# Chunked scan of a Mamba-2 layer: the running sums are spread over the partitions by transfers through DRAM in place of TensorE

## The chip, the cores and the metric

One core of a Trainium2 chip runs the whole program. The metric is the device time of one execution in microseconds (us). TensorE is called PE here, VectorE DVE, ScalarE ACT and GpSimd POOL; SP is the engine that issues the weight loads.

## The reference, cut to what matters

The program computes two transformer-like blocks in float32 on 256 rows of width 1024. The first layer is a Mamba-2 mixer, and only its scan is touched. In the reference it reads:

```python
a = da.astype(jnp.float32).reshape(b, c, CHUNK, g, r).transpose(0, 1, 3, 4, 2)
a_cs = jnp.cumsum(a, axis=-1)
decay_mat = jnp.exp(segsum(a))        # exp(cs[l] - cs[s]) for s <= l, else 0
cb = jnp.einsum("bclgn,bcsgn->bcgls", cc, bc)
y_diag = jnp.einsum("bcgls,bcgrls,bcsgrp->bclgrp", cb, decay_mat, xc)
```

There are 32 heads of 64 channels in 8 groups. Their steps `da` (256 rows by 32 heads) are summed along the rows. For each head a matrix of decays `exp(cs[l] - cs[s])` is multiplied elementwise with the group's scores `C.B`, and the product is applied to `x`. The kernel does it without the chunks of the reference, as one causal matrix of 256 by 256 per head. Only the upper part is kept, as 256 + 128 columns on 128 partitions.

## The kernel before

The weights come in units of 1 MB, in the fixed order `ORDER`. SP loads each into one of six ring slots. ACT rounds it to a high part (`split` in the ACT program, L489), DVE takes the difference as the low part (`split` in the DVE program, L2074), and PE multiplies with three products per tile (L1094 to L1096). Each engine's order is written out by hand, and all waits are semaphores. DVE's and ACT's `split(u)` for the unit used four places later stand in each stage's own program.

The scan works on 16 pairs of heads, `hp` = 0 to 15. The order on each engine is a loop over `hp`:

- **PE**: on odd pairs `scores` of the next group (L1291, L1292), then `running(hp + 2)`, half a weight unit of the gate projection (`z_half`, 24 matmuls at L1094 to L1096), `head_y(hp)` (L1307, L1308), and on even pairs from 4 `group_sums` (L1315). For pairs 12 to 15 `z_half` is over and `out_early` does tiles of the output projection after `head_y`.
- **DVE**: `decay_arg(hp + 2)` (L2175, L2176), `skip(hp)` (L2183), on odd pairs `y_low` (L2196) and `y_norm` (L2190), on even pairs a `split`.
- **ACT**: `decay(hp + 1)`, which is the exp in place in the buffer `dec` (L606), the roots, the silu of the gate with two table loads (`z_read`, L572, L618), squares, and on even pairs a `split`.
- **POOL**: multiplies `dec` by the scores in place (L2931), then `gated(hp - 1)`, which multiplies the result of `skip(hp - 1)` by the gate (L2925).

`dec` has three buffers, taken in turn. `running(hp)` spreads the running sums of a pair's two heads over all 128 partitions: the sums lie as rows in `csT`, as a high and a low part on 64 partitions, and a matmul with one broadcast column of the selector `pick` copies one of them to 128 partitions of a PSUM bank. `decay_arg` adds to it the negated running sum of each row (`ncs`) and the mask, from PSUM to `dec`:

```python
stt(dec[hp % 3][:, c, 0:T], o, ncs[:, n:n + 1], mask_neg, ALU.add, ALU.add)
last = stt(dec[hp % 3][:, c, T:T + P], o[:, P:T], ncs[:, 32 + n:33 + n], mask_neg[:, 0:P], ALU.add, ALU.add)
```

`skip(hp)` waits for `head_y(hp)`; `head_y(hp)` waits for POOL's product of pair `hp` (`m_ready`); POOL's product waits for the exp, and the exp for `decay_arg`. Ahead of the scan PE sums `da` by matmuls into PSUM (L1258 to L1264), ACT copies the sums to `csT` (L576), and DVE takes the low part (L2158) and scales `x` by `dt` in eight instructions (L2162).

Of the kernel before, what the change touches and what calls it, by code (L numbers as in the profile page):

```python
# [5 lines left out]
F32 = mybir.dt.float32  # L6
F32R = mybir.dt.float32r
ACT = mybir.ActivationFunctionType
# [3 lines left out]
P = 128  # L12
# [209 lines left out]
def build(nc, x, weights, small, consts, levels, onehot, cols, rows, ln_rows, rms_rows, b_mod, rel_bias, out):  # L222
    with ExitStack() as ctx:
        def mem(name, kib, shape, dt=F32):
            return nc.alloc_sbuf_tensor_at(name, shape, dt, offset=16512 + int(kib * 1024))
# [7 lines left out]
        h_dram = nc.dram_tensor("h_rows", (T, D), F32)  # L233

# [51 lines left out]
        dec = [mem(f"decay{b}", (96, 99, 130)[b], [P, 2, 384]) for b in range(3)]  # L286
# [193 lines left out]
        def _(act):  # L480
# [66 lines left out]
            A(small_hi[:, :], small_raw[:, :], ACT.Copy).then_inc(S["small_act"], 1)  # L547
            A(pick[0:32, :], const[0:32, 0:32], ACT.Copy)
            A(pick[32:64, :], const[32:64, 32:64], ACT.Copy).then_inc(S["small_act"], 1)
# [26 lines left out]
            A(csT[0:64, :], PS[0:64, 6, 0:T], ACT.Copy).then_inc(S["small_act"], 1)  # L576
# [31 lines left out]
            act.wait_ge(S["scan_init"], 4)  # L608
# [194 lines left out]
            act.wait_ge(S["scan_init"], 5)  # L803
# [84 lines left out]
            act.wait_ge(S["scan_init"], 5)  # L888
# [200 lines left out]
        def _(pe):  # L1089
# [171 lines left out]

            twice = da_twice.rearrange("p (t n) -> p t n", t=TT)
            mm(PS[0:64, 6, 0:T], twice[:, 0, :], triu_ones, start=True, stop=False)
            mm(PS[0:64, 6, P:T], twice[:, 1, :], triu, start=False, stop=True).then_inc(S["small_mm"], 1)  # L1264
# [73 lines left out]
            pe.wait_ge(S["scan_init"], 3)  # L1338
            running(0)
            running(1)  # L1340
            z_half(1, 1)
            for hp in range(PAIRS):
                if hp % 2 == 1 and hp < PAIRS - 1:
                    scores((hp + 1) // 2)
                if hp < PAIRS - 2:
                    running(hp + 2)
                if hp < 12:
                    z_half(2 + hp // 2, hp % 2)
                head_y(hp)
                if hp >= 12:  # L1350
                    out_early(hp - 12)
                if hp % 2 == 0 and hp >= 4:
                    group_sums((hp - 4) // 2)
# [711 lines left out]
        def _(dve):  # L2065
# [60 lines left out]
            for n in range(16):  # L2126
                dve.wait_ge(S["conv_first"], 2 * n + 2)
                for c in range(2):
                    for b in range(1, 4):
                        k = 4 * (2 * n + c) + 3 - b  # L2130
                        a = acc[n % 2][:, c, b:T]
                        last = stt(a, PS[:, n % 4, c * T:(c + 1) * T - b], cc["conv_w"][:, k:k + 1], a, ALU.mult,  # L2132
                                   ALU.add)
                        if not (c == 1 and b == 3):
                            step(last)
                last.then_inc(S["conv_done"], 1)
                if n == DT_AFTER + 3:
                    softplus(dt_all, 64, S["dt_exp"])
                    step(stt(da_all.rearrange("p (t n) -> p t n", t=TT), dt_all.rearrange("p (t n) -> p t n", t=TT),
                             -1.0, rr["a_log"].rearrange("p (o n) -> p o n", o=1).to_broadcast([P, TT, 32]), ALU.mult,  # L2140
                             ALU.mult))
# [3 lines left out]
                    last.then_inc(S["da_done"], 1)  # L2145
# [10 lines left out]
            ts(ncs, PS[:, 5, 0:64], -1.0, None, ALU.mult).then_inc(S["small_read"], 1)  # L2156
            dve.wait_ge(S["small_act"], 2 + 1)
            tt(csT[32:64, :], PS[32:64, 6, 0:T], csT[32:64, :].bitcast(F32), ALU.subtract).then_inc(S["small_read"], 1)  # L2158
# [70 lines left out]
            def ln_part(r, t, c, last_unit, banks):  # L2229
# [7 lines left out]
                if r == 0:  # L2237
                    dve.wait_ge(S["early_dma"], 16)
# [51 lines left out]
            def mlp(m, mods):  # L2290
# [13 lines left out]
                if m == 0:  # L2304
                    dve.wait_ge(S["early_dma"], 32)
# [604 lines left out]
        def _(pool):  # L2910
            pool.memset(warm[:, :].bitcast(F32), 0.0).then_inc(S["scan_init"], 1)
            pool.wait_ge(S["scan_init"], 1)
            pool.memset(csT[64:P, :].bitcast(F32), 0.0).then_inc(S["scan_init"], 1)
            pool.memset(pick[64:P, :].bitcast(F32), 0.0).then_inc(S["scan_init"], 1)
            pool.wait_ge(S["scan_init"], 3)
# [10 lines left out]

            for hp in range(PAIRS):
# [6 lines left out]
                if hp >= 1:  # L2934
                    gated(hp - 1)
            gated(PAIRS - 1)
# [191 lines left out]
```

## Time and profile before

| | |
|---|---|
| median of 3 runs | 1233.81 us (1233.64 to 1235.23) |
| profiled execution, device time | 1236.31 us |
| its span, first to last instruction | 1234.4 us |
| mean granted TensorE clock | 0.994 of 2.4 GHz |
| PE busy | 1209.5 us, 98% of the span |
| DVE busy | 832.3 us, 67% |
| ACT busy | 597.1 us, 48% |
| POOL busy | 110.7 us, 9% |
| scan, from the first to the last pair | about 121 to 200 us after the start |

Busy times count the instruction itself, not waits, branches or the issue of DMAs. Matmuls are pipelined and their ends are modelled, so that a busy PE is not one at its peak. In rows of the timeline, the first number is the start in us from the span's beginning, the second the duration, and a bracket at the end gives the idle time ahead of the instruction and what ended it.

### The profile page before, as it was taken

Reading aid. Unit: us, or ns where it says so; the run is one execution under the profiler, and the core shown is the slowest. Engines: PE = TensorE matmul, PEld = TensorE weight load, DVE = VectorE, ACT = ScalarE, POOL = GpSimd, SP = SyncE. Lnnn points to the kernel's source line nnn. Section 1 sums busy time; section 2 is a strip of 40 time slices with the busy share of each in tenths; the row PEclk is TensorE's granted clock in tenths of the full one; section 3 lists DMA queues with packets and bytes.
Section 4 is the critical chain, followed back from the end, with each engine's and each line's share of the span. In section 5 each row is a group of like instructions: output and inputs, shape, how many; then the busy total and the mean of one; then the engine's idle time right before and its main releaser. Section 6 shows DMA issues by size and latency. Waiting matters only on the chain.

```text
span 1234.4 us, 18300 instructions
## 1 busy us (share of the span) xinstructions
PE 1209.5 (98%) x7571; PEld 978.1 (79%) x7571; DVE 832.3 (67%) x1114; ACT 597.1 (48%) x798; POOL 110.7 (9%) x102
## 2 busy tenths in 40 slices
PE   9999999999999999999999999999999999999997
PEld 8999987899999799889999978987987864444442
DVE  5989777778878875777786575686747653344334
ACT  6665896254444475745444445584733322222222
POOL 0000752110000000000000000000710000000000
PEclk9999999999999999999999999999999989999999
DMA  9543334487887653246776535442125779999994
GB/s 368 179 171 136 128 112 163 185 329 273 310 302 277 213 201 137 103 176 241 273 300 211 200 136 214 168 152 101 67 103 183 295 276 411 422 421 420 421 420 189
DMA packets 42311, 289.73 MB, mean 235 GB/s; under 512 B 4685, under 2 KB 5093, under 8 KB 8432
## 3 DMA queue, kind: packets, MB, share of 16 engines
q1 hardware_dynamic: 36400, 252.76, 53.5%
q0 software_dynamic: 5824, 35.74, 7.6%
q8 instruction: 63, 1.03, 0.3%
q14 instruction: 24, 0.20, 0.0%
HBM read 286.38 MB, written 2.11 MB: 234 GB/s over the span
## 4 chain that ended last, share of the span: by engine, by line
PE 81%; DVE 12%; ACT 4%; issue 1%; DMA 1%; SPq 0%; POOL 0%; DVEq 0%; ACTq 0%
PE banks L1094 18%; PE banks L1095 17%; PE banks L1096 17%; PE banks L1889 9%; PE banks L1929 5%; DVE w_lo L2074 4%; DVE conv L2132 3%; PE banks L1702 2%; DMA raw<-weights 1%; PE banks L1941 1%; PE banks L1851 1%; ACT w_hi L489 1%; PE banks L1173 1%; PE banks L1307 1%; PE banks L1819 1%
## 5 line engine op out<-in xcount | busy, mean ns | idle before, releaser
L2074 DVE TENSOR_TENSOR w_lo<-raw,w_hi 128x2048 fp32r<-128x2048 f32 x142 | 326.4, 2303 | 78.7 <-ACT w_hi L489 78.6
L1094 PE MATMUL banks<-hT_hi,w_hi 128*128 128x256 f32 x1104 | 313.6, 284 | 0.0
L1096 PE MATMUL banks<-hT_hi,w_lo 128*128 128x256 f32 x1104 | 312.3, 283 | 0.0
L1095 PE MATMUL banks<-hT_lo,w_hi 128*128 128x256 f32 x1104 | 312.3, 283 | 0.0
L489 ACT ACTIVATE w_hi<-raw 128x2048 fp32r<-128x2048 f32 x142 | 270.4, 1908 | 16.3 <-DMA raw<-weights 16.2
L1094 PEld LDWEIGHTS banks<-hT_hi,w_hi 128*128 128x128 f32 x1104 | 211.5, 192 | 2.4 <-issue 1.2
L1095 PEld LDWEIGHTS banks<-hT_lo,w_hi 128*128 128x128 f32 x1104 | 211.6, 192 | 1.1
L1096 PEld LDWEIGHTS banks<-hT_hi,w_lo 128*128 128x128 f32 x1104 | 211.6, 192 | 0.0
L1889 PE MATMUL banks<-raw_m,half_group_T 128*64 128x512 f32 (+1 forms) x512 | 109.7, 579 | 0.1
L1094 PE MATMUL banks<-w_hi,act_hi 128*128 128x512 f32 x256 | 100.2, 391 | 0.4 <-DVE act_lo L2295 0.4
L1095 PE MATMUL banks<-w_lo,act_hi 128*128 128x512 f32 x256 | 99.9, 390 | 0.0
L1096 PE MATMUL banks<-w_hi,act_lo 128*128 128x512 f32 x256 | 99.6, 389 | 0.0
L1094 PE MATMUL banks<-w_hi,hT_hi 128*128 128x512 f32 (+1 forms) x240 | 91.8, 383 | 1.8 <-DVE hT_lo L2080 1.2
L1889 PEld LDWEIGHTS banks<-raw_m,half_group_T 128*64 128x64 f32 x512 | 36.5, 137 | 69.8 <-issue 68.4
L1096 PE MATMUL banks<-w_hi,hT_lo 128*128 128x512 f32 (+1 forms) x240 | 87.9, 366 | 0.0
L1095 PE MATMUL banks<-w_lo,hT_hi 128*128 128x512 f32 (+1 forms) x240 | 87.9, 366 | 0.0
L2323 DVE SCALAR_TENSOR_TENSOR mod<-mod_raw,col,mod 128x512 f32<-128x512 f32 x96 | 72.0, 750 | 2.6
L645 ACT ACTIVATE relu<-banks 128x512 f32<-128x512 f32 x32 | 19.1, 598 | 88.0 <-PE banks L1096 88.0
L659 ACT ACTIVATE act_hi<-relu_sq 128x512 fp32r<-128x512 f32 x28 | 17.7, 632 | 87.5 <-PE banks L1096 87.5
L1929 PE MATMUL banks<-raw_m,pair_gated_T 128*64 128x512 f32 x256 | 58.5, 598 | 0.5 <-ACT pair_gated_T L1032 0.5
L1096 PEld LDWEIGHTS banks<-w_hi,act_lo 128*128 128x128 f32 x256 | 48.1, 188 | 10.3
L1094 PEld LDWEIGHTS banks<-w_hi,act_hi 128*128 128x128 f32 x256 | 48.2, 188 | 9.9 <-DVE act_lo L2295 0.8
(484 smaller groups left out, 1874.2 us busy)
## 6 DMA issues: line engine op xcount, KB each, us to landing
raw<-weights SPq DMA_DIRECT2D x142, 1024.0 KB, 4.8
raw_m<-weights SPq DMA_DIRECT2D x94, 1024.0 KB, 14.6
mod_raw<-weights POOLq DMA_DIRECT2D x24, 1024.0 KB, 5.2
ln_gain_bias<-ln_rows POOLq DMA_DIRECT2D x4, 1024.0 KB, 6.1
raw<-weights SPq DMA_DIRECT2D x4, 512.0 KB, 7.5
h<-x SPq DMA_DIRECT2D x2, 512.0 KB, 5.0
h<-x POOLq DMA_DIRECT2D x1, 1024.0 KB, 5.7
rms_gain<-rms_rows POOLq DMA_DIRECT2D x2, 512.0 KB, 5.7
```

The costliest lines, as they stand in the source:

```text
L489: A(hi[u % RING][:, :], raw[u % RING][:, :], ACT.Copy).then_inc(S["w_hi_done"], 1)
L645: A(rbuf[e % 2][:, :], PS[:, e if e < 2 else (e + 2) % 4, :], ACT.Relu).then_inc(S["relu_done"], 1)
L659: A(aTh[e % 2][:, :, :], sbuf[e % 2][:, :].rearrange("p (c t) -> p c t", c=2), ACT.Copy).then_inc(S["act_hi"], 1)
L1094: mm(out, a[0], b[0], start=start, stop=False)
L1095: mm(out, a[0], b[1], start=False, stop=False)
L1096: return mm(out, a[1], b[0], start=False, stop=stop)
L1702: last = mm(tr_bank(0, b)[:, n, :], lhsT(4 * t + n), rhs(4 * t + n), start=True, stop=True)
L1889: last = mm(o, x[:, kk, c:c + 64], w[k], start=kk == 0, stop=kk == 7)
L1929: last = mm(o, eT[:, k, 64 * n:64 * n + 64], w[n][:, k, 512 * c:512 * c + 512], start=k == 0, stop=k == 1)
L2074: tt(lo[u % RING][:, :], raw[u % RING][:, :], hi[u % RING][:, :].bitcast(F32), ALU.subtract).then_inc(S["w_lo_done"], 1)
L2132: last = stt(a, PS[:, n % 4, c * T:(c + 1) * T - b], cc["conv_w"][:, k:k + 1], a, ALU.mult, ALU.add)
L2323: last = stt(a, mraw[n % 2][:, s, :], cc["c"][:, c:c + 1], a, ALU.mult, ALU.add)
```

## The change

PE sums the steps into 32 rows only. ACT copies these to `cs_rows` (32 partitions by 256 values). POOL writes them to a DRAM tensor of 32 KB, waits, and reads the rows of the first two pairs back, repeated on all partitions, straight into the buffers `dec[0]` and `dec[1]` (512 KB). For each later pair one transfer of 256 KB (`sums_in`) fills `dec[hp % 3]`. POOL issues it for pair `hp + 2` in its iteration `hp`, behind `gated(hp - 1)`. `decay_arg` waits for the transfer and works in place from SBUF to SBUF: first the two narrow adds that read the second half, then a wait on DVE's own semaphore, then the two wide ones. `running`, `pick`, `csT`, `da_twice` and the wait of the later `out_early` go. The order of DVE's loop is unchanged.

```diff
-        csT = mem("sums_parts", 128, [P, T], F32R)
-        da_twice = mem("da_twice", 129, [P, 128])[:, :]
-        pick = mem("pick", 202, [P, 32], F32R)
+        cs_rows = mem("sums_rows", 128, [32, T])
...
-            A(csT[0:64, :], PS[0:64, 6, 0:T], ACT.Copy).then_inc(S["small_act"], 1)
+            A(cs_rows[:, :], PS[0:32, 6, 0:T], ACT.Copy).then_inc(S["small_act"], 1)
...
-            def running(hp):
-
-                wait(pe, S["d_read"], hp - 1)
-                for c in range(2):
-                    o, one = PS[:, 2 + hp % 2, c * T:(c + 1) * T], pick[:, 2 * hp + c:2 * hp + c + 1].to_broadcast([P, P])
-                    last = mm(o, one, csT[:, :], start=True, stop=True)
-                last.then_inc(S["csb_done"], 1)
...
-                pe.wait_ge(*((S["z_done"], 7 + i) if i < 2 else (S["d_read"], PAIRS - 3 + i)))
+                if i < 2:
+                    pe.wait_ge(S["z_done"], 7 + i)
...
-                if hp < PAIRS - 2:
-                    running(hp + 2)
...
-                    for c in range(2):
-                        last = dve.tensor_copy(da_twice.rearrange("p (t o n) -> p t o n", t=TT, o=2)[:, :, c, :],
-                                               da_all.rearrange("p (t n) -> p t n", t=TT))
...
-            dve.wait_ge(S["small_act"], 2 + 1)
-            tt(csT[32:64, :], PS[32:64, 6, 0:T], csT[32:64, :].bitcast(F32), ALU.subtract).then_inc(S["small_read"], 1)
+            dve.wait_ge(S["silu_done"], 16)
...
             def decay_arg(hp):
-                dve.wait_ge(S["csb_done"], hp + 1)
-                wait(dve, S["y_done"], hp - 2)
+                dve.wait_ge(S["decay_in"], 16 * max(hp, 1))
                 for c in range(2):
-                    n, o = 2 * hp + c, PS[:, 2 + hp % 2, c * T:(c + 1) * T]
-                    stt(dec[hp % 3][:, c, 0:T], o, ncs[:, n:n + 1], mask_neg, ALU.add, ALU.add)
-                    last = stt(dec[hp % 3][:, c, T:T + P], o[:, P:T], ncs[:, 32 + n:33 + n], mask_neg[:, 0:P],
-                               ALU.add, ALU.add)
+                    n, d = 2 * hp + c, dec[hp % 3][:, c, :]
+                    last = stt(d[:, T:T + P], d[:, P:T], ncs[:, 32 + n:33 + n], mask_neg[:, 0:P], ALU.add, ALU.add)
+                step(last)
+                for c in range(2):
+                    n, d = 2 * hp + c, dec[hp % 3][:, c, 0:T]
+                    last = stt(d, d, ncs[:, n:n + 1], mask_neg, ALU.add, ALU.add)
                 last.then_inc(S["d_read"], 1)
...
+            def sums_in(hp):
+                pool.dma_start(dec[hp % 3][:, :, 0:T], bass.AP(cs_dram, 2 * hp * T, [[0, P], [T, 2], [1, T]])
+                               ).then_inc(S["decay_in"], 16)
+
+            pool.wait_ge(S["small_act"], 2 + 1)
+            pool.dma_start(cs_dram[:, :], cs_rows[:, :]).then_inc(S["early_dma"], 16)
+            pool.wait_ge(S["early_dma"], 16)
+            pool.dma_start(dec_first[:, :, 0:T], bass.AP(cs_dram, 0, [[0, P], [T, 4], [1, T]])
+                           ).then_inc(S["decay_in"], 16)
+            pool.wait_ge(S["d_read"], 1)
+            sums_in(2)
             for hp in range(PAIRS):
...
                 if hp >= 1:
                     gated(hp - 1)
+                    if hp + 2 < PAIRS:
+                        sums_in(hp + 2)
```

## Rows read from the trace of the kernel before

**Rows 1.** Busy time by stretch (us): two pairs of the scan each

```profile
150.80:160.50 9.70, 9.70 (x77) 8.70 (x76) 6.74 (x13) 8.85 (x13) 5.36 (x5) 1.00 0.33 110
170.20:180.00 9.80, 9.80 (x79) 8.70 (x77) 8.12 (x16) 8.94 (x13) 5.63 (x5) 1.00 0.31 109
```

**Rows 2.** Chain that ended last, pieces of `running`

```profile
121.08 0.47 PE banks L1299 x4
...
151.69 0.43 PE banks L1299 x2
...
186.59 0.24 PE banks L1299 x2
```

**Rows 3.** Timeline of DVE

```profile
121.35 0.48 DVE L2175 SCALAR_TENSOR_TENSOR decay<-banks,tiny,const 128x256 f32<-128x256 f32 x1 [1.31 <-PE banks L1299]
...
128.98 0.47 DVE L2183 SCALAR_TENSOR_TENSOR y_skip<-xbcT,col,banks 128x256 f32<-128x256 f32 x1
...
146.13 0.48 DVE L2183 SCALAR_TENSOR_TENSOR y_skip<-xbcT,col,banks 128x256 f32<-128x256 f32 x1 [2.29 <-PE banks L1308]
146.53 2.28 DVE L2074 TENSOR_TENSOR w_lo<-raw,w_hi 128x2048 fp32r<-128x2048 f32 x1
148.73 0.48 DVE L2175 SCALAR_TENSOR_TENSOR decay<-banks,tiny,const 128x256 f32<-128x256 f32 x1
...
149.77 0.34 DVE L2176 SCALAR_TENSOR_TENSOR decay<-banks,tiny,const 128x128 f32<-128x128 f32 x1
...
161.48 0.48 DVE L2183 SCALAR_TENSOR_TENSOR y_skip<-xbcT,col,banks 128x256 f32<-128x256 f32 x1 [0.89 <-PE banks L1308]
...
189.55 0.47 DVE L2183 SCALAR_TENSOR_TENSOR y_skip<-xbcT,col,banks 128x256 f32<-128x256 f32 x1
```

**Rows 4.** Timeline of POOL in the scan

```profile
142.59 0.74 POOL L2925 TENSOR_TENSOR zT<-y_skip,zT 128x256 f32<-128x256 f32 x1 [0.26 <-DVE y_skip L2183]
...
146.69 2.73 POOL L2925 TENSOR_TENSOR zT<-y_skip,zT 128x256 f32<-128x256 f32 x1 [0.30 <-DVE y_skip L2183]
149.38 1.83 POOL L2931 TENSOR_TENSOR decay<-decay,cb 128x768 f32<-128x768 f32 x1
...
162.04 0.85 POOL L2925 TENSOR_TENSOR zT<-y_skip,zT 128x256 f32<-128x256 f32 x1 [1.05 <-DVE y_skip L2183]
```

**Rows 5.** DMA issues: KB each, us from issue to landing

```profile
bias_rows<-bias_table POOLq DMA_DIRECT2D x1, 1024.0 KB, 10.0
...
level_masks<-levels POOLq DMA_DIRECT2D x1, 512.0 KB, 3.8
...
bias_table<-bias_table_sb POOLq DMA_DIRECT2D x1, 12.0 KB, 1.7
```

**Rows 6.** Timeline of POOL's queue: DMA issues

```profile
747.91 0.52 POOL L2976 DMA_DIRECT2D bias_table<-bias_table_sb  x1 [5.62 <-DVE bias_table_sb L2451]
749.89 0.94 POOL L2979 DMA_DIRECT2D bias_rows<-bias_table  x1 [1.46 <-DMA bias_table<-bias_table_sb]
```

**Rows 7.** DMA from 750 to 762: packets, MB, share of 16 engines

```profile
q0 software_dynamic: 272, 1.05, 30.3%
```

**Rows 8.** Granted clock (seventh figure, ahead of DMA share), and PE's timeline there

```profile
992.00:993.00 1.00, 0.04 (x1) 0.00 (x0) 0.83 (x6) 0.00 (x0) 0.00 (x0) 1.00 1.06 270
...
995.00:996.00 1.00, 1.00 (x5) 0.94 (x5) 0.27 (x2) 0.00 (x0) 0.00 (x0) 0.50 0.97 393
...
1000.00:1001.00 1.00, 1.00 (x6) 1.00 (x5) 0.20 (x2) 0.60 (x1) 0.00 (x0) 0.50 0.00 0
...
993.78 0.41 PE L1789 MATMUL banks<-picked,const 128*128 128x36 f32 x2 [1.75 <-DVE picked L2708]
```

**Rows 9.** Start and end of the scan: timelines of ACT, PE, DVE

```profile
112.12 0.36 ACT L576 ACTIVATE sums_parts<-banks 64x256 fp32r<-64x256 f32 x1
...
195.21 0.66 PE L1307 MATMUL banks<-decay,X 128*64 128x256 f32 x4
...
95.72 0.30 DVE L2143 COPY da_twice<-da 128x64 f32<-128x64 f32 x2
```

More of the change, by code:

```diff
@@ L233, in build @@
         h_dram = nc.dram_tensor("h_rows", (T, D), F32)
+        cs_dram = nc.dram_tensor("running_sums", (32, T), F32)
         raw = [mem(f"raw{j}", 16 * j, [P, UNIT]) for j in range(RING)]
@@ L281, in build @@
         yTl = mem("yT_lo", 136, [P, XT_TILES, T], F32R)
-        csT = mem("sums_parts", 128, [P, T], F32R)
-        da_twice = mem("da_twice", 129, [P, 128])[:, :]
-        pick = mem("pick", 202, [P, 32], F32R)
+        cs_rows = mem("sums_rows", 128, [32, T])
         acc = [mem(f"conv{b}", 184 + 2 * b, [P, 2, T]) for b in range(2)]
-        dec = [mem(f"decay{b}", (96, 99, 130)[b], [P, 2, 384]) for b in range(3)]
+        dec_first = mem("decay_first", 96, [P, 4, 384])[:, :, :]
+        dec = [dec_first[:, 0:2, :], dec_first[:, 2:4, :], mem("decay2", 130, [P, 2, 384])[:, :, :]]
         cbs = [mem(f"cb{b}", 133 + 1.5 * b, [P, 384]) for b in range(2)]
@@ L546, in _ @@
             act.wait_ge(S["const_in"], 64)
-            A(small_hi[:, :], small_raw[:, :], ACT.Copy).then_inc(S["small_act"], 1)
-            A(pick[0:32, :], const[0:32, 0:32], ACT.Copy)
-            A(pick[32:64, :], const[32:64, 32:64], ACT.Copy).then_inc(S["small_act"], 1)
+            A(small_hi[:, :], small_raw[:, :], ACT.Copy).then_inc(S["small_act"], 2)
             A(cc["c"], cc["c"], ACT.Silu)
@@ L606, in decay @@
                 A(dec[hp % 3][:, :, :], dec[hp % 3][:, :, :], ACT.Exp).then_inc(S["exp_done"], 1)
-            act.wait_ge(S["scan_init"], 4)
+            act.wait_ge(S["scan_init"], 2)
             act.preload_act_table_set("natural_log_exp_and_others")
@@ L802, in _ @@
             tile_high(4, 1, 4)
-            act.wait_ge(S["scan_init"], 5)
+            act.wait_ge(S["scan_init"], 3)
             plain_splits("mlp1", 1, 31)
@@ L887, in _ @@
             act.preload_act_table_set("natural_log_exp_and_others")
-            act.wait_ge(S["scan_init"], 5)
+            act.wait_ge(S["scan_init"], 3)
             for i, n in enumerate(L2_ORDER):
@@ L1260, in _ @@
             mm(PS[:, 5, 32:64], triu, da[:, 1, :], start=False, stop=True)
-            twice = da_twice.rearrange("p (t n) -> p t n", t=TT)
-            mm(PS[0:64, 6, 0:T], twice[:, 0, :], triu_ones, start=True, stop=False)
-            mm(PS[0:64, 6, P:T], twice[:, 1, :], triu, start=False, stop=True).then_inc(S["small_mm"], 1)
+            mm(PS[0:32, 6, 0:T], da[:, 0, :], triu_ones, start=True, stop=False)
+            mm(PS[0:32, 6, P:T], da[:, 1, :], triu, start=False, stop=True).then_inc(S["small_mm"], 1)
             def x_rows(n):
@@ L1337, in _ @@
             scores(0)
-            pe.wait_ge(S["scan_init"], 3)
-            running(0)
-            running(1)
             z_half(1, 1)
@@ L2138, in _ @@
                     softplus(dt_all, 64, S["dt_exp"])
-                    step(stt(da_all.rearrange("p (t n) -> p t n", t=TT), dt_all.rearrange("p (t n) -> p t n", t=TT),
-                             -1.0, rr["a_log"].rearrange("p (o n) -> p o n", o=1).to_broadcast([P, TT, 32]), ALU.mult,
-                             ALU.mult))
-                    for c in range(2):
-                        last = dve.tensor_copy(da_twice.rearrange("p (t o n) -> p t o n", t=TT, o=2)[:, :, c, :],
-                                               da_all.rearrange("p (t n) -> p t n", t=TT))
-                    last.then_inc(S["da_done"], 1)
+                    stt(da_all.rearrange("p (t n) -> p t n", t=TT), dt_all.rearrange("p (t n) -> p t n", t=TT),
+                        -1.0, rr["a_log"].rearrange("p (o n) -> p o n", o=1).to_broadcast([P, TT, 32]), ALU.mult,
+                        ALU.mult).then_inc(S["da_done"], 1)
                 if n < 15:
@@ L2155, in _ @@
             dve.wait_ge(S["small_mm"], 1 + 1)
-            ts(ncs, PS[:, 5, 0:64], -1.0, None, ALU.mult).then_inc(S["small_read"], 1)
-            dve.wait_ge(S["small_act"], 2 + 1)
-            tt(csT[32:64, :], PS[32:64, 6, 0:T], csT[32:64, :].bitcast(F32), ALU.subtract).then_inc(S["small_read"], 1)
+            ts(ncs, PS[:, 5, 0:64], -1.0, None, ALU.mult).then_inc(S["small_read"], 2)
+            dve.wait_ge(S["silu_done"], 16)
             for n in range(8):
@@ L2237, in ln_part @@
                 if r == 0:
-                    dve.wait_ge(S["early_dma"], 16)
+                    dve.wait_ge(S["early_dma"], 32)
                 s = slice(512 * c, 512 * c + 512)
@@ L2304, in mlp @@
                 if m == 0:
-                    dve.wait_ge(S["early_dma"], 32)
+                    dve.wait_ge(S["early_dma"], 48)
                 for e in range(3, CHUNKS):
```

3 lines of the change are left out of this document (removed).

## The prediction

> **What bounds the kernel now.** I read the page first. Its chain of waits puts 81% of the span on PE, and PE is busy in 98% of it, so time is won or lost where PE's order is held up. Then the busy times by stretch, for the scan alone. Two pairs take 9.7 us, PE is busy in all of it, and ACT follows with 8.9 us, DVE with 7 to 8 us, POOL with 5.5 us [rows 1]. The clock is full and the DMA engines are busy a third of the time. The reader is to see that PE bounds the scan, with no engine far behind, and that a pair lasts 4.86 us. Next, the chain that ended last in order of time: `running` stands on it in 15 pieces, one of 0.47, six of 0.43 and eight of 0.24 us, 5.0 us in all [rows 2]. This is what the change can win. Last come the timelines of DVE and POOL, for the order in which one pair hands over to the next. `skip(0)` starts at 128.98 and `skip(13)` at 189.55, so thirteen steps took 60.57 us [rows 3].
>
> **What goes.** PE loses 32 matmuls, worth at most 5.0 us as long as PE stays the bound. DVE loses the two copies into `da_twice`, 0.30 us [rows 9], ahead of a stage where it is nearly always busy; I count 0.2 us. The low part of the sums and the wait for ACT's copy go as well, 1.3 us of DVE that now lie ahead of its scaling of `x`, and PE's first scores wait for the last of these for a few tenths. The wait that `out_early` loses never cost anything. The two selector copies on ACT and the two clears on POOL lie in the first 25 us, beside waits for weights: nothing.
>
> **The start.** ACT copies the sums at 112.12 [rows 9] and POOL issues the write at about 112.5. From the issue of a write of 12 KB to the issue that waited for it the trace has 749.89 - 747.91 = 1.98 us, of which 1.7 us is the way to its landing [rows 5, 6]. Reading 512 KB back then costs the same 1.98 us plus twice the 0.91 us worked out below, 3.8 us. The first sums are there at about 118.3, or near 120.5 if the weight load of that moment is in the way. `decay_arg(0)` began at 121.35 [rows 3]. So the start is between 1.5 us earlier and 1 us later; I take 0.5 us earlier. Behind POOL's new waits stands only its product of pair 0, which needs the same data.
>
> **The new loop.** This decides. In POOL's program `sums_in(hp + 2)` stands behind `gated(hp - 1)`, which waits for `skip(hp - 1)`. In DVE's program `decay_arg(hp + 2)`, which now waits for that transfer, stands ahead of `skip(hp)`. So each `skip` starts a transfer, and the next `skip` cannot start before it has landed: one full trip by DVE, POOL, DRAM and DVE per pair, with nothing to overlap it. Before, `decay_arg(hp + 2)` waited for PE only, and that was done early. Behind DVE's new wait stand `skip`, the low parts of the weights, `y_low` and `y_norm`. I sum one trip from the start of a `skip`:
>
> - To the end of `gated`. On an odd pair 161.48 to 162.04 + 0.85 = 162.89, 1.41 us [rows 3, 4]. On an even pair DVE goes straight on to the low part of a weight unit (146.53, 2.28 us), and `gated`, started at 146.69, took 2.73 us instead of 0.74 and ended at 149.42: 3.29 us [rows 3, 4]. POOL did not get through beside that DVE instruction. On later even pairs of the trace this was missed only because ACT's rounding came late. In the new loop ACT has some 13 us for two pairs and 8.9 us of work [rows 1], so the unit is ready and the collision is the rule. On pair 0 ACT is still late, which leaves 3.29 - 1.99 = 1.30 us.
> - The transfer. No row shows 256 KB from DRAM on this queue. From below, 12 KB take 1.98 us with the waker's reaction. From above, 512 KB beside a weight load took 3.8 us to land; and `bias_rows`, 1 MB in the same pieces of 1 KB beside four weight loads, took 10.0 us [rows 5], of which a quarter of what lies over 1.7 us is 2.1 us, again 3.8 us. With 0.28 us of reaction that is 4.1 us. For the value between I take the engine time of those 1 KB pieces: 30.3% of 12 us for 1 MB [rows 7] is 3.64 us, a quarter is 0.91 us. In the new loop the scan's weight load has room beside it. So 1.98 + 0.91 = 2.9 us, and 0.05 us to the issue.
> - `decay_arg`. It takes 148.73 to 149.77 + 0.34 [rows 3], 1.38 us, less 0.08 us of overlap into `skip`. The same four instructions with a wait in the middle: 1.42 us. That SBUF is read in place of PSUM I cost at nothing; bounds are 0.1 us either way per instruction.
>
> An odd trip is 1.41 + 0.05 + 2.9 + 1.42 = 5.78 us, an even one 7.66 us, pair 0 5.67 us. Thirteen trips (pairs 3 to 15 have a transfer of their own in the loop): 5.67 + 6 x 7.66 + 6 x 5.78 = 86.3 us. That is 25.7 us more than 60.57. PE's work, 4.86 - 0.33 = 4.5 us a pair, lies below every trip, so the removed matmuls win nothing there.
>
> **The end.** After `skip(13)` no transfer is left. Pair 15 needs `gated(13)` (1.41 us) and POOL's product (1.83 us), so its `head_y` starts about 3.3 us after `skip(13)`. Before it was 195.21 - 189.55 = 5.66 us [rows 3, 9], as PE still had work that it now does while waiting: 2.3 us won. Against it stands the clock. In this trace PE stood from about 992 to 993.8 and ran at 0.50 from 995 to 1001 [rows 8], six us at half speed, so 3.0 us lost. In even trips PE will stand 7.66 - 4.5 = 3.2 us. Inside the loop such a fall is covered: `decay_arg` of a pair ends two trips before its `skip`, and exp, product and `head_y` need less than one of them. At the exit it isn't, as PE bounds what follows. I count one fall, 3.0 us.
>
> **Sum.** 25.7 - 2.3 + 3.0 - 0.5 - 0.2 = 25.7 us. The profiled execution took 1236.31 us for a span of 1234.4 us, so 1262.0 us. It stands 2.5 us above the median of 1233.81 us, to which the forecast is made: 1259.5 us. With the transfer at its bounds (13 x -0.9 or +1.2 us) it is 1248 or 1275 us.
>
> **A rule weighed.** A stretch of the trace has `gated` at 2.73 us beside DVE's subtraction of two SBUF operands [rows 4]. The Trainium skill (SBUF — State Buffer, "SBUF: two separate sides") says that a DVE instruction with two SBUF inputs and a GpSimd instruction that reads SBUF exclude each other for the whole instruction, whoever starts first. By it the new `decay_arg`, which took its first operand from PSUM before, joins the excluded ones, and speaks against the change.
>
> **Rivals.**
>
> - *The transfers are hidden.* PE stays the bound and wins 5.0 + 0.5 + 0.2 us: 1228 us. For it: the DMA engines are idle two thirds of the scan. Against it: a trip of 4.5 us needs a transfer with reaction under 4.5 - 2.9 = 1.6 us on odd pairs, and 12 KB took 1.98 us. It ends on the other side, and decides from 1.6 us down. 5%.
> - *POOL gets through.* `gated` starts ahead of the low part on even pairs, or the transfer nears its lower bound. Six trips less 1.99 us: 1247.5 us. For it: most even pairs of the trace were so. Against: the reason for it, ACT being late, goes. 17%.
> - *Something more in each trip.* Either the transfer takes 3.8 us (1271 to 1275 us), or `decay_arg` and POOL's product meet: on an odd pair the product ends at about 1.46 + 0.6 + 1.83 = 3.9 us and the sums come at 4.36 us, so a product that starts 0.5 us late (ACT's exp late) holds DVE for up to its 1.83 us, six times, 11 us: 1270 us. Or PE's clock falls in every even trip; a pair is then up to 9.0 us of PE's work against a mean trip of 6.64 us, 13 x 2.4 = 31 us if it never rises, half of that if it rises as soon as PE no longer stands: 1275 us. That is the rule of the Trainium skill (TensorE: Matmul & The Clock Gate, "HAM oscillation — how this bites in real kernels"), that waits between groups of matmuls slow the clock anew each time; rows 8 show one such fall. 20%.
> - *The two effects nearly cancel*, with a floor transfer and no collision: 1234 us. 3%.
>
> The forecast has 55%, with a range of its own of 1252 to 1268 us. The whole range reaches to the neighbours on both sides, 1243 to 1279 us, and leaves out the hidden transfers, the cancelling and the far ends. 0.2%, 2.5 us, is about what a measurement of this kernel can tell from no change. Faster 0.05, same 0.03, slower 0.92.
>
> **What the new profile would show.** Right: `decay_arg` on DVE waits for a DMA in nearly every pair; steps from `skip` to `skip` alternate near 5.8 and 7.7 us; `gated` takes about 2.7 us on even pairs; transfers land in about 2.6 us; PE waits for POOL's product ahead of `head_y`, and its clock is below 1.00 somewhere near the end of the scan. Wrong: steps stay at 4.9 us with no DMA wait on DVE (hidden), or all near 5.7 us (no collision), or landings near 4 us.

## The result, and the profile of the changed kernel

The changed kernel takes 1272.58 us (median of 4 runs, 1270.62 to 1275.92) against 1234.52 us of the kernel before, run beside it: a ratio of 1.0316 (95% interval 1.0304 to 1.0328), slower by 38 us. The profiled execution has a span of 1271.2 us against 1234.4 us. Slower was forecast, but by 25.7 us; the forecast's own range ended at 1268 us. The time lies inside the whole range (1243 to 1279 us), in the part that belongs to the rival "something more in each trip".

The page of the changed kernel, its busy line for PE and the chain that ended last, by engine:

```profile
PE 1216.9 (96%) x7539; PEld 981.7 (77%) x7539; DVE 833.6 (66%) x1111; ACT 598.4 (47%) x796; POOL 127.4 (10%) x116
...
PE 72%; DVE 12%; issue 6%; ACT 4%; POOL 3%; DMA 3%; SPq 0%; DVEq 0%; POOLq 0%; ACTq 0%
```

PE was 81% of the chain before. POOL, DMA and "issue" are now 12% of it, where they were 2%, and that is the scan. (Line numbers in the rows are those of each kernel's own code.) DVE's timeline there, start and duration in us, in brackets the idle time ahead and what ended it (pairs 2 to 4, then pairs 9 and 10; these answer to [rows 3]):

```profile
143.72 0.47 DVE L2163 SCALAR_TENSOR_TENSOR y_skip<-xbcT,col,banks 128x256 f32<-128x256 f32 x1
144.11 2.28 DVE L2058 TENSOR_TENSOR w_lo<-raw,w_hi 128x2048 fp32r<-128x2048 f32 x1
150.44 0.61 DVE L2153 SCALAR_TENSOR_TENSOR decay<-decay,tiny,const 128x128 f32<-128x128 f32 x2 [4.05 <-DMA decay<-running_sums]
151.09 0.88 DVE L2157 SCALAR_TENSOR_TENSOR decay<-decay,tiny,const 128x256 f32<-128x256 f32 x2
151.89 0.48 DVE L2163 SCALAR_TENSOR_TENSOR y_skip<-xbcT,col,banks 128x256 f32<-128x256 f32 x1
156.73 0.61 DVE L2153 SCALAR_TENSOR_TENSOR decay_first<-decay_first,tiny,const 128x128 f32<-128x128 f32 x2 [4.36 <-DMA decay_first<-running_sums]
...
158.18 0.47 DVE L2163 SCALAR_TENSOR_TENSOR y_skip<-xbcT,col,banks 128x256 f32<-128x256 f32 x1
...
188.59 0.48 DVE L2163 SCALAR_TENSOR_TENSOR y_skip<-xbcT,col,banks 128x256 f32<-128x256 f32 x1
...
197.51 0.61 DVE L2153 SCALAR_TENSOR_TENSOR decay<-decay,tiny,const 128x128 f32<-128x128 f32 x2 [6.24 <-DMA decay<-running_sums]
...
198.96 0.47 DVE L2163 SCALAR_TENSOR_TENSOR y_skip<-xbcT,col,banks 128x256 f32<-128x256 f32 x1
```

POOL's timeline of pairs 2 and 3 (answers to [rows 4]):

```profile
144.27 2.70 POOL L2902 TENSOR_TENSOR zT<-y_skip,zT 128x256 f32<-128x256 f32 x1 [2.98 <-DVE y_skip L2163]
146.92 0.74 POOL L2905 DMA_DIRECT2D decay<-running_sums  x1
147.69 1.82 POOL L2919 TENSOR_TENSOR decay_first<-decay_first,cb 128x768 f32<-128x768 f32 x1
...
152.45 0.72 POOL L2902 TENSOR_TENSOR zT<-y_skip,zT 128x256 f32<-128x256 f32 x1 [2.94 <-DVE y_skip L2163]
153.12 0.74 POOL L2905 DMA_DIRECT2D decay_first<-running_sums  x1
```

Read the two together and the loop is the one predicted. `skip(3)` starts at 151.89, its gating ends at 153.17, the transfer is issued at 153.12, the decay argument starts at 156.73 and `skip(4)` at 158.18. An even trip is 2 us longer because the gating takes 2.70 us beside `w_lo`. The waits from 112 to 245 us (us in all, times, longest) show it in all pairs:

```profile
POOL zT L2902 <- DVE y_skip L2163: 49.1, 15, 5.1
DVE decay_first L2153 <- DMA decay_first<-running_sums: 37.9, 10, 6.2
...
DVE decay L2153 <- DMA decay<-running_sums: 17.2, 5, 6.2
```

The steps from `skip(0)` to `skip(13)` are 6.43, 6.28, 8.17, 6.29, 8.40, 6.20, 9.46, 6.35, 10.37, 6.55, 10.28, 6.47 and 8.64 us: 99.9 us, where [rows 3] gave 60.57 and the forecast 86.3. An odd trip in clean air is 0.5 us over the forecast; the three above 9 us are something else. In each of them a 1 MB weight load was issued beside the transfer (at 174.98, 191.93 and 208.79, the transfers at 176.00, 191.82 and 208.73). The transfers of one odd and one slow even trip (queue: packets, MB, share of 16 engines; then KB and us from issue to landing):

```profile
q0 software_dynamic: 80, 0.26, 21.1%
...
decay_first<-running_sums POOLq DMA_DIRECT2D x1, 256.0 KB, 3.6
```

```profile
q1 hardware_dynamic: 144, 1.05, 51.6%
q0 software_dynamic: 80, 0.26, 9.9%
issues: line engine op xcount, KB each, median us to landing
raw<-weights SPq DMA_DIRECT2D x1, 1024.0 KB, 4.9
decay<-running_sums POOLq DMA_DIRECT2D x1, 256.0 KB, 5.7
```

The first, from 152.9 to 157.4 us, is alone: 21.1% of 4.5 us is 0.95 us of engine time, as estimated (0.91), yet it lands after 3.6 us. The second, from 191.5 to 198 us, shares the engines with a 1 MB weight load and needs 5.7 us. The start of the scan, DVE and then POOL:

```profile
121.05 0.61 DVE L2153 SCALAR_TENSOR_TENSOR decay_first<-decay_first,tiny,const 128x128 f32<-128x128 f32 x2 [2.23 <-DMA decay_first<-running_sums]
...
123.14 2.71 DVE L2157 SCALAR_TENSOR_TENSOR decay_first<-decay_first,tiny,const 128x256 f32<-128x256 f32 x2
...
128.90 1.27 DVE L2153 SCALAR_TENSOR_TENSOR decay<-decay,tiny,const 128x128 f32<-128x128 f32 x2 [0.85 <-DMA decay<-running_sums]
...
131.01 0.47 DVE L2163 SCALAR_TENSOR_TENSOR y_skip<-xbcT,col,banks 128x256 f32<-128x256 f32 x1
```

```profile
123.70 1.86 POOL L2919 TENSOR_TENSOR decay_first<-decay_first,cb 128x768 f32<-128x768 f32 x1
```

The first sums come 0.3 us earlier than before (121.05 against 121.35), but the wide pass at 123.14 meets POOL's product and takes 2.71 us instead of 0.88, and `skip(0)` starts 2.0 us late. Last, the clock (seventh figure) early in the scan and at its exit, and the last `head_y`:

```profile
144.00:157.50 13.50, 9.22 (x49) 7.78 (x48) 5.01 (x10) 7.49 (x8) 8.47 (x6) 0.75 0.21 70
...
228.00:240.00 12.00, 10.33 (x52) 7.73 (x53) 8.62 (x16) 4.72 (x8) 4.41 (x5) 1.00 0.30 99
```

```profile
234.54 0.66 PE L1295 MATMUL banks<-decay_first,X 128*64 128x256 f32 x4
```

The clock does fall while PE stands (0.75 to 0.87 on the mean of stretches of about 14 us from 144 to 228 us), and it is full again at the exit. `head_y(15)` is 39.3 us later than in [rows 9].

### The profile page after: what moved, and what is told of

It is laid out like the page before. It is cut to its first block, busy times and chain, and to the rows that moved or that the text cites. A ratio compares the mean times of both kernels' runs of the same rounds, so it can differ in the third digit from the quotient of the medians.

```text
span 1271.2 us, 18236 instructions
## 1 busy us (share of the span) xinstructions
PE 1216.9 (96%) x7539; PEld 981.7 (77%) x7539; DVE 833.6 (66%) x1111; ACT 598.4 (47%) x796; POOL 127.4 (10%) x116
## 4 chain that ended last, share of the span: by engine, by line
PE 72%; DVE 12%; issue 6%; ACT 4%; POOL 3%; DMA 3%; SPq 0%; DVEq 0%; POOLq 0%; ACTq 0%
PE banks L1092 16%; PE banks L1093 15%; PE banks L1094 15%; PE banks L1873 8%; PE banks L1913 5%; DVE conv L2116 3%; DVE w_lo L2058 3%; PE banks L1686 2%; POOL decay_first L2919 1%; DMA raw<-weights 1%; PE banks L1925 1%; PE banks L1835 1%; ACT w_hi L489 1%; PE banks L1171 1%; DMA decay_first<-running_sums 1%
```

## The experiments

All are edits of the changed kernel. Ratios are to the kernel before, run beside each; "over" is the median less the median of the kernel before in those runs, and differences between experiments are differences of that column; "steps" is the time from `skip(0)` to `skip(13)` in the profile.

| kernel | median us | over us | ratio (95% interval) | steps us |
|---|---|---|---|---|
| before | 1234.52 | 0 | 1 | 60.6 |
| changed | 1272.58 | 38.1 | 1.0316 (1.0304 to 1.0328) | 99.9 |
| 1 issued ahead of the gating | 1245.10 | 11.2 | 1.0088 (1.0072 to 1.0103) | 71.0 |
| 2 split waits for the gating | 1265.01 | 31.1 | 1.0247 (1.0229 to 1.0265) | 92.3 |
| 3 a quarter of the bytes | 1269.17 | 35.3 | 1.0284 (1.0267 to 1.0301) | 94.9 |
| 4 PE kept busy | 1272.91 | 39.0 | 1.0307 (1.0284 to 1.0331) | 96.3 |
| 5 weight loads later | 1269.62 | 35.8 | 1.0289 (1.0273 to 1.0305) | 95.8 |
| 6 issued ahead of the product | 1249.85 | 16.1 | 1.0132 (1.0116 to 1.0148) | 77.2 |
| 7 = 6 and 2 | 1250.85 | 17.1 | 1.0140 (1.0124 to 1.0156) | 77.3 |
| 8 issued by SP, and 2 | 1245.27 | 11.5 | 1.0099 (1.0081 to 1.0118) | 71.7 |
| 9 issued by SP, mask in PSUM | 1232.64 | -1.7 | 0.9991 (0.9982 to 0.9999) | 58.2 |
| 10 = 6, mask in PSUM | 1236.42 | 2.1 | 1.0011 (1.0002 to 1.0021) | 63.0 |
| 11 mask in PSUM alone | 1275.91 | 41.6 | 1.0344 (1.0331 to 1.0357) | 101.4 |
| 12 = 9 and 2 | 1239.91 | 5.2 | 1.0043 (1.0029 to 1.0056) | 66.6 |

**1. The transfer ahead of the gating.**

```
                 if hp >= 1:
-                    gated(hp - 1)
                     if hp + 2 < PAIRS:
+                        pool.wait_ge(S["y_done"], hp)
                         sums_in(hp + 2)
+                    gated(hp - 1)
```

Each of the three buffers also gets a semaphore of its own, since two transfers can now be under way.

> Each sums_in is issued ahead of gated, behind a wait for the head_y that last read its buffer, and each of the three buffers has a semaphore of its own; no work is left out. Theory (the trip skip, gated, transfer, decay_arg, skip is closed by POOL's order alone): the trip is broken, a pair falls back to PE's 4.5 to 5 us, DVE's waits for the transfers shrink from 55 us to under 15 us, 1228 to 1240 us. Rival (the transfers or POOL's work are too long in themselves, whatever their place): trips stay over 6 us, 1255 us or more.

1245.1 us, between the two: 27 of the 38 us come back, so the chain through the gating was most of the loss, but not all. DVE's waits for transfers fall from 55 to about 16 us. Its timeline and POOL's show a second obstacle that the chain had hidden:

```profile
155.04 2.17 DVE L2156 SCALAR_TENSOR_TENSOR decay_first<-decay_first,tiny,const 128x128 f32<-128x128 f32 x2 [0.43 <-DMA decay_first<-running_sums]
```

```profile
155.16 1.90 POOL L2922 TENSOR_TENSOR decay_first<-decay_first,cb 128x768 f32<-128x768 f32 x1
```

The decay argument's narrow pass, 0.61 us alone, now runs beside the product and takes 2.17 us.

**2. The split behind the gating.**

```
                 if hp % 2 == 0:
+                    if hp < 14:
+                        dve.wait_ge(S["yg_done"], hp + 1)
                     split(...)
```

> DVE's low part of the weights on even pairs 0 to 12 waits until gated of that pair is done; nothing else changes. Theory (gated's 2.7 us beside the subtraction lies in the trip): gated falls to about 0.75 us, six even trips shorten by 2.0 us each, 12 us faster than the changed kernel, about 1260 us. Rival (the time goes to another wait, as the transfer is then issued into the weight load): under 4 us faster, 1269 us or more.

The gatings of the even pairs take 0.73 to 0.74 us, and the steps shrink by 7.6 us of the 12 that six long gatings cost. The rest went into transfers that now meet a weight load: DVE's longest wait rises to 6.77 us. The collision of gating and split is real and is worth about 7 us.

**3. Fewer bytes.**

```
-pool.dma_start(dec[hp % 3][:, :, 0:T], bass.AP(cs_dram, 2 * hp * T, [[0, P], [T, 2], [1, T]])
+n, w = (2, T) if hp < 3 else (1, P)
+pool.dma_start(dec[hp % 3][:, 0:n, 0:w], bass.AP(cs_dram, 2 * hp * T, [[0, P], [T, n], [1, w]])
```

> From pair 3 on a transfer carries 128 values of one head (64 KB in 128 pieces of 512 bytes) in place of 256 KB, and decay_arg reads the mask and a constant in place of the sums and the row's sum, so that the running sums of pairs 3 to 15 are left out. Theory (the bytes are what makes the transfer 3.6 us where nothing else moves): it falls to about 2.4 us, 13 x 1.2 = 16 us faster, 1255 to 1259 us. Rival (it is fixed time of the queue): landings stay above 3.2 us, 1268 to 1274 us.

```profile
decay_first<-running_sums POOLq DMA_DIRECT2D x9, 64.0 KB, 3.2
```

Three quarters of the bytes gone take 0.5 us off the landing, 3.7 to 3.2, and 3 us off the time. Bytes are a small part; the fixed time rules.

**4. PE kept busy.**

```
                     z_half(2 + hp // 2, hp % 2)
+                if 2 <= hp <= 12:
+                    unread(2, 10)
                 head_y(hp)
```

`unread` issues matmuls of 512 columns whose result nobody reads.

> PE does ten more matmuls of 512 columns, 2.3 us at full clock, into a free bank ahead of head_y in pairs 2 to 12; they are work added, read by nobody. Theory (the clock's falls in the scan are covered, as the trip does not pass through PE): the granted clock in the scan is near 1.00 and the time within 2.5 us of the changed kernel, 1270 to 1275 us. Rival (the half clock lengthens the trips, through z_read or group_sums): 5 us or more faster, 1267 us or less.

```profile
144.00:157.50 13.50, 12.95 (x86) 11.05 (x86) 5.07 (x10) 7.58 (x8) 8.55 (x6) 1.00 0.27 83
```

The clock is 1.00 here instead of 0.75 (0.94 instead of 0.80 from 144 to 228 us), and the time is that of the changed kernel within its interval. Most trips are no shorter (the odd ones 6.19 to 6.65 us, the even ones of pairs 2, 4, 6 and 12 from 8.20 to 9.32), as PE isn't what the loop waits for. But two long trips are: 10.37 and 10.28 us became 8.20 and 8.32. SP waits for PE to be done with a unit before it loads the next, and PE is done sooner. So two weight loads go out 2.4 and 4.6 us earlier, ahead of the transfers (191.90 and 206.72) instead of beside them:

```profile
189.51 0.33 SPq L463 DMA_DIRECT2D raw<-weights  x1
...
204.16 0.33 SPq L463 DMA_DIRECT2D raw<-weights  x1
```

So `head_y(15)` comes 3.9 us earlier (230.65), and the time shows none of it, as what follows takes 3.0 us longer in this profile, with the same work in it. The clock's fall lengthens no trip by itself; through the times of the loads it was in the way of 3.6 us of the steps.

**5. Weight loads later.**

```
+                n_z = u - RING - at("in", 16)
+                if 2 <= n_z <= 7:
+                    sp.wait_ge(S["decay_in"], 16 * (2 * n_z - 1))
                 if u < 2:
```

> Part tried: the six weight loads that fall into the scan, each held back until the transfer that it met in the changed kernel has landed. Nothing is left out of the computation. Theory, that the weight loads lengthen the transfers of the even pairs: their landings, 4.8 to 5.7 us in the changed kernel, fall to 3.5 to 3.8; five or six steps become 1 to 2 us shorter, the sum of the 13 steps falls from 99.9 to 92 to 95, and the time from 1272.6 to 1264 to 1268 us. Rival, that the even pairs are late for another reason (the split beside POOL's gating alone), or that a load held back is missed later or meets the next transfer instead: landings of 4.8 us or more remain, or PE waits for weights, and the time stays at 1270 or more.

1269.6 us falls between the two. The even steps are now all alike, 8.25 to 8.70 us, and a transfer takes 3.5 to 4.0 us from issue to decay argument in every pair, so the three steps above 9 us were the weight loads. That was worth 4 us of the steps and 2 us of the time, less than the 5 to 8 us of steps expected, since only three transfers had been hit hard.

**6. The transfer ahead of the product.** With the semaphores of experiment 1. The issue behind the gating goes, and so does the wait for the first decay argument ahead of `sums_in(2)`:

```
+            sums_in(2)
             for hp in range(PAIRS):
+                if 1 <= hp and hp + 2 < PAIRS:
+                    pool.wait_ge(S["y_done"], hp)
+                    sums_in(hp + 2)
                 pool.wait_ge(S["exp_done"], hp + 1)
```

> Part tried: POOL issues the transfer of pair p+2 as soon as the product of pair p-1 has been read, ahead of its product of pair p instead of behind it and behind the gating; each of the three buffers has a semaphore of its own. Nothing is left out of the computation. Theory, that POOL's order is what is left of the loss once the transfer no longer waits for the gating (the version before this one issued it behind the product: steps 6.1 and 4.35 us, 1245.1 us): the transfer has two steps to land, DVE waits for it under 3 us in all, the even steps fall to 5.3 to 5.8 (issue 0.74, product 1.83, gating 2.7) and the sum of the 13 steps to 63 to 67; 1236 to 1242 us. Rival, that the latency of a transfer and what follows it (3.6, 1.44, the exponential, the product, the matmuls) sets the step: DVE still waits for transfers in most pairs, the sum stays at 69 or more and the time at 1244 or more.

The time is the rival's, the mechanism neither's. DVE waits for no transfer any more after the start (0.27 us in one pair), as the theory had it, and yet the kernel takes 1249.9 us, 5 us more than when it issues later. DVE and POOL:

```profile
155.74 3.37 DVE L2156 SCALAR_TENSOR_TENSOR decay_first<-decay_first,tiny,const 128x128 f32<-128x128 f32 x2
159.14 0.88 DVE L2160 SCALAR_TENSOR_TENSOR decay_first<-decay_first,tiny,const 128x256 f32<-128x256 f32 x2
```

```profile
157.13 1.82 POOL L2924 TENSOR_TENSOR decay_first<-decay_first,cb 128x768 f32<-128x768 f32 x1
```

The narrow pass, now free to start, lasts to the end of the product (158.95). With the sums early, nothing keeps the decay argument out of the product's way.

**7. Experiments 6 and 2 together.**

> Parts tried: the transfer issued ahead of POOL's product, as in the kernel before this one, and DVE's split of an even pair waiting until POOL has gated that pair, so that the two do not run beside each other. Nothing is left out of the computation. Theory, that the long gating is what is then left of the loss: gatings of 0.7 to 0.9 us, steps of 4.3 to 4.8 us, their sum 57 to 62 against 60.6 of the kernel before the change, 1228 to 1236 us: no slower than before. Rival, that the split, put back, makes the next step's decay argument late by what it saves, as part of it came back when this was done alone: sum of 65 or more, 1240 us or more.

Gatings of 0.7 to 0.9 us, and no gain: 1250.9 us. The rival's number came, though the passes of 2.2 to 3.1 us beside the product, not a late split, make up the steps.

**8. Issued by SP.** The transfers leave POOL's program; SP issues the two of a z unit ahead of that unit's weight load, with semaphores of its own. With experiment 2's wait.

```
+                n_z = u - RING - at("in", 16)
...
+                if 2 <= n_z <= 8:
+                    sums_in(2 * n_z - 1)
+                    if n_z < 8:
+                        sums_in(2 * n_z)
                 if u >= RING:
                     sp.wait_ge(S["unit_done"], u - RING + 1)
```

> Parts tried: the transfers of pairs 2 to 15 are issued by SP among the weight loads (each load behind the two transfers that its pair needs) instead of by POOL, and DVE's split waits for the gating as in the kernel before this one. Nothing is left out of the computation. Theory, that what costs time is where in POOL's order the transfer stood and not the transfer: DVE waits for transfers under 5 us in all, the sum of the 13 steps is 55 to 62, the time 1226 to 1236 us and within 5 us of the kernel before this one. Rival, that transfers which share SP's queue with 1 MB weight loads wait behind them (a load took 4.8 us to land): every second landing 5 us or more, DVE waits 15 us or more in all, 1242 us or more.

1245.3 us, the rival's time for another reason. The transfers land later than on POOL's queue (4.7 us), but DVE waits for only one, at the start. Its passes and its split stand beside the product here too (149.85 to 151.75 and 153.59 to 155.44 on POOL):

```profile
150.07 2.37 DVE L2175 SCALAR_TENSOR_TENSOR decay_first<-decay_first,tiny,const 128x256 f32<-128x256 f32 x2
...
153.67 3.92 DVE L2076 TENSOR_TENSOR w_lo<-raw,w_hi 128x2048 fp32r<-128x2048 f32 x1 [0.84 <-POOL zT L2922]
```

**9. Issued by SP, the mask in PSUM.** If two SBUF operands are the cause, moving one of them should end it. The split isn't held back.

```
-    last = stt(d, d, ncs[:, n:n + 1], mask_neg, ALU.add, ALU.add)
+    last = stt(d, d, ncs[:, n:n + 1], PS[:, 2, 0:T], ALU.add, ALU.add)
...
+            dve.wait_ge(S["x_read"], 8)
+            step(dve.tensor_copy(PS[:, 2, 0:T], mask_neg))
             decay_arg(0)
```

The narrow pass likewise; `out_early` waits again for the last decay argument, which reads that bank.

> Parts tried: the transfers issued by SP as in the kernel before this one, and the mask copied once into a free bank of PSUM, from which both passes of the decay argument read it, so that each pass has one input in SBUF instead of two; the split is not held back for the gating. Nothing is left out of the computation. Theory, that with the transfers out of the way what is left is DVE's decay argument, which now reads two operands in SBUF and is stopped by POOL's product (in the kernels that issue early its passes took 2.2 to 2.8 and 2.4 to 3.1 us instead of 0.6 and 0.9, while those of the kernel before the change read PSUM and took 0.3 to 0.5 each beside a product): no pass pair takes over 1 us, the steps come back to 4.1 to 4.4 and 5.3 to 5.8 us, their sum to 58 to 62, and the time to 1231 to 1237 us. Rival, that the passes were long for another reason, or that the split and the gating set the step anyway: sum of 66 or more, 1240 us or more.

1232.6 us, as the theory had it: the whole loss is back, and 0.1% more (interval 0.01 to 0.18%), too little to tell from no change here. DVE and POOL:

```profile
148.57 0.60 DVE L2170 SCALAR_TENSOR_TENSOR decay_first<-decay_first,tiny,banks 128x128 f32<-128x128 f32 x2
149.20 0.87 DVE L2174 SCALAR_TENSOR_TENSOR decay_first<-decay_first,tiny,banks 128x256 f32<-128x256 f32 x2
```

```profile
146.53 2.71 POOL L2921 TENSOR_TENSOR zT<-y_skip,zT 128x256 f32<-128x256 f32 x1 [1.81 <-DVE y_skip L2180]
149.21 1.84 POOL L2932 TENSOR_TENSOR decay_first<-decay_first,cb 128x768 f32<-128x768 f32 x1
```

The passes run beside the gating and the product at their own speed.

**10. Experiment 6 with the mask in PSUM.** The edits of 6 and of the mask, as above.

> Parts tried: the transfers issued by POOL ahead of its product, and the mask read from PSUM as in the kernel before this one; the split is not held back for the gating. Nothing is left out of the computation. Theory, that POOL's issue (0.74 us of POOL a pair) is then all that is left against the issue from SP: even steps of 5.6 to 6.2, sum 62 to 66, 1236 to 1241 us, that is 3 to 6 us behind the kernel before this one and 9 or more ahead of the same order of issue with the mask in SBUF (1249.9). Rival, that the mask's place makes no difference here: sum of 74 or more, 1247 us or more.

1236.4 us and 63.0 us of steps, as expected. The even steps are not the 5.6 to 6.2 us expected but 4.0 to 5.0; the long ones, up to 6.2 us, are odd. Against 6 the mask's place alone is worth 14 us. Against 9, POOL's issue costs 3.8 us. `skip(0)` starts at 128.52, 0.5 us earlier than before. That is the size forecast for the changed kernel, but here pair 2's transfer was issued at 115.19 instead of 122.88.

**11. The mask alone.** The changed kernel with the mask's edit only.

> Part tried: the mask read from PSUM, alone, in the changed kernel with its transfers where they were. Nothing is left out of the computation. Theory, that in the changed kernel the wait for the transfer comes last and hides the meeting of decay argument and product: the sum of the 13 steps falls by 3 us at most (96.5 to 99.9), the time is 1269 to 1274 us. Rival, that the two operands in SBUF already cost the changed kernel time by themselves: sum of 95 or less, 1267 us or less.

1275.9 us, just past the theory's range and far from the rival's. Behind a wait for a transfer the passes met no product anyway: the twelve steps behind the first take 93.0 us against 93.5. Two things make it slower. The first step is 8.40 us instead of 6.43: its gating now meets the split, too, and takes 2.72 us. And `out_early` stands in its put-back wait for the last decay argument:

```profile
231.90 0.50 PE L1092 MATMUL banks<-w_hi,yT_hi 128*128 128x512 f32 x1 [1.77 <-DVE decay_first L2156]
```

From `skip(13)` to `head_y(15)` it takes 5.5 us, and 3.6 in the changed kernel. At the start the split, which took 2.28 us in the changed kernel, now meets POOL's first two products (123.25 to 126.87):

```profile
123.48 5.55 DVE L2057 TENSOR_TENSOR w_lo<-raw,w_hi 128x2048 fp32r<-128x2048 f32 x1
```

So `skip(0)` starts at 130.39, only 0.6 us earlier than in the changed kernel.

**12. Experiment 9 with the split behind the gating.**

> Parts tried: transfers issued by SP and the mask in PSUM, which together took the changed kernel back to the time of the kernel before (1232.6 against 1234.3 us), and DVE's split of an even pair held back for the gating on top. Nothing is left out of the computation. Theory, that the split only changes which POOL operation it meets: behind the gating comes POOL's product, the split is stopped by it (3.9 us instead of 2.3, as in the kernel with both but the mask in SBUF), the next decay argument is late by that, the even steps are 5.3 to 6.0 instead of 4.0, the sum of the 13 steps is 60 to 66 and the time 1234 to 1241 us. Rival, that the gating of 2.7 us is a loss of its own, which comes back as it did when the split was held back in the changed kernel (7.6 us of the steps): sum 56 or less, 1230 us or less, faster than both kernels.

1239.9 us, as the theory had it. The steps lie just past its range (66.6 us; the long even ones 6.0 to 6.6 us). The split has merely changed its partner:

```profile
148.31 3.94 DVE L2075 TENSOR_TENSOR w_lo<-raw,w_hi 128x2048 fp32r<-128x2048 f32 x1 [0.85 <-POOL zT L2923]
```

```profile
148.27 1.82 POOL L2934 TENSOR_TENSOR decay_first<-decay_first,cb 128x768 f32<-128x768 f32 x1
```

## Why the prediction came out as it did

| term, us against the kernel before | predicted | measured |
|---|---|---|
| pair 0's trip | 5.67 | 6.43 |
| six odd trips, mean | 5.78 | 6.36 |
| six even trips, mean | 7.66 | 9.22 |
| loop, over 60.57 | +25.7 | +39.3 |
| start | -0.5 | +2.0 |
| end, `skip(13)` to `head_y(15)` | -2.3 | -2.0 |
| clock at the exit | +3.0 | 0 |
| behind the scan | none | -2.5 |
| span | +25.7 | +36.8 |

The copies into `da_twice` (-0.2 us) lie in the start's row and can't be told apart.

**The loop was the right one.** Experiment 1 shows it: the issue moved by one line in POOL's program, with its wait, gives 27 us back. Removing 32 matmuls won nothing in it, as forecast, and the gating beside the split came on all six even pairs (2.70 to 2.72 us) and none of the odd.

**The step that failed is the transfer, "1.98 + 0.91 = 2.9 us".** Its second half was right (0.95 us of engine time). The first was the way of a 12 KB write, and it isn't a floor that a repeated read shares: with 64 KB instead of 256 the read still takes 3.2 us (experiment 3). Alone the transfer takes 3.5 to 3.8 us from its issue to the decay argument, 0.6 to 0.9 us more a trip than counted. The upper bound of the prediction, 4.1 us with reaction, held for these. It was the first of the three reasons of the rival "something more in each trip". The other two, the meeting with POOL's product and the clock, lengthened no trip by themselves. Why 64 KB still need 3.2 us stays open. POOL's product right behind the issue (153.89 behind 153.12) does not seem to be the reason: in experiment 1 POOL stands for 1.17 us behind the issue at 146.23, no weight load moves, and the 256 KB land after 3.7 us all the same. The Trainium skill (DMA: Bandwidth & Descriptors, "Anatomy of one DMA — SWDGE (gpsimd) path") gives about 2.0 us plus the bytes over 436 GB/s for a DMA issued by GpSimd; that makes an estimate of 2.6 us for 256 KB. This trace does not agree with it: 3.6 us for a transfer alone.

**With it failed "the scan's weight load has room beside it".** In bytes it has, but a landing beside a load took 4.8 to 5.7 us. Three even steps of 9.46 to 10.37 us came of it, and experiment 5 made all of them 8.25 to 8.70 us. Of the loop's 13.6 us above the forecast, some 7 are the transfer's own length (13 trips of 0.5 to 0.6 us, the way to the issue being 0.2 us shorter than counted on the first odd pairs). The other 6 lie in even trips longer than the first, 8.17 us; experiment 5 gave 4 of them back.

**The start** was right for the first sums and wrong behind them. "That SBUF is read in place of PSUM I cost at nothing" failed here: the pass that met the product took 1.8 us longer, and the narrow pass of pair 2 0.7. What that cost the start is less, 0.6 us by experiment 11, as the split then meets the products instead. In the loop it cost nothing, as the passes come behind a DMA wait (experiment 11). It became the second bound as soon as that wait was gone: 14 us between experiments 6 and 10. It had been weighed by a rule and left out of the sum; the rival that held it expected it in the changed kernel, where the later transfers kept it away.

The rule was that of the Trainium skill (SBUF — State Buffer, "SBUF: two separate sides"): a DVE instruction with two SBUF inputs and a GpSimd instruction reading SBUF shut each other out for the whole instruction, and one with a single SBUF input, outside the two-port modes, doesn't take part. These runs agree on both: 3.37 us with the mask in SBUF, 0.60 and 0.87 us with it in PSUM.

**The clock** fell in the scan and lengthened no trip by itself; what it cost through the times of the weight loads is in experiment 4. At the exit it was full, so the 3.0 us counted did not come. Behind the scan the changed kernel's profile is 2.5 us shorter, which was not counted: 1.0 us between about 741 and 748 us, and 1.5 us later, where [rows 8] had six us at half clock. In the changed kernel, 1 us windows there:

```profile
1034.00:1035.00 1.00, 1.00 (x4) 0.81 (x3) 0.86 (x7) 0.00 (x0) 0.00 (x0) 0.50 0.98 393
...
1037.00:1038.00 1.00, 1.00 (x8) 0.91 (x7) 0.25 (x2) 0.60 (x1) 0.00 (x0) 1.00 0.00 0
```

Only about three us are slow. That the change won these 2.5 us isn't shown. With the same work behind the scan, the profiles take from 1034.8 us (experiment 9) to 1039.7 us (experiment 4) from `head_y(15)` to the end, the kernel before 1039.2 and the changed one 1036.7, and executions of the kernel before alone range from 1232.3 to 1236.6 us.

**The whole loss**, from the changed kernel to experiment 9, is 39.8 us: 22.0 for the transfer in the chain (to 6), 14.0 for the decay argument against the product (6 to 10), 3.8 for POOL's issue (10 to 9). The second shows only once the first is gone. Taken in the other order, the mask first, it wins nothing (experiment 11), and the transfer out of the chain is then worth 39.5 us (11 to 10). In 9, PE is busy in 53.6 of the 56 us from 144 to 200, so it is mostly PE that bounds the scan again. Its thirteen steps take 58.2 us where they took 60.6, but `head_y(15)` comes only 0.8 us earlier than before (194.41): all that is seen there of the 5 us that the removed matmuls could win.

## What to carry to other kernels

Before work is moved from an engine to a transfer, look where the issue stands in its engine's program: behind an instruction that needs the result of the consumer's engine, it closes a round trip that no spare bandwidth shortens. Take the price of a transfer from one of its own shape and queue, beside the traffic it will meet, and not from the engine time of its bytes. And when an operand moves from PSUM to SBUF, look which of its instructions now have two SBUF inputs and what GpSimd does beside them; a wait can hide that cost until it is mended.

## What the runs showed of the hardware

- A read of 256 KB from DRAM, repeated on 128 partitions and issued by POOL, landed after 3.5 to 3.7 us alone, 64 KB after 3.2 to 3.3; issued by SP among weight loads 4.6 to 5.0 us (medians). A write of 32 KB took 1.9 us.
- A DVE instruction with two SBUF inputs and a POOL product: 0.61 became 2.17 to 3.37 us for the narrow passes, 2.28 became 3.92 to 3.94 us for the split, 5.55 beside two products. With one input in PSUM, the passes took 0.59 to 0.61 and 0.87 us in all pairs of four kernels (experiments 9 to 12).
- With PE standing 26 of the 84 us from 144 to 228, the granted clock was 0.75 to 0.87 on the mean of stretches of about 14 us; it was back at 1.00 for the last pairs. It lengthened no trip by itself, but moved two weight loads to the time of a transfer, which made two trips 2 us longer each.
